# Linear attention and the output mix as one program, and five single PSUM banks for the down projection

### What is the reference?

```python
def head_norm(o, center):
    if center:
        o = o - jnp.mean(o, -1, keepdims=True)
    return o * lax.rsqrt(jnp.mean(o * o, -1, keepdims=True) + NORM_EPS)

# layer 0: mixer = concat(MLA attention, retention); layer 1: concat(GLA, windowed attention)
y = head_norm(o, True) * norm_g;  r = y * silu(rg)          # retention (GLA: center=False)
S_new, o = linear_chunk_step(S, q, k, v, g)                 # per chunk, causal, state S (64 x dv)
m = concat([a, r], -1) @ w_out                              # "mix", 1024 -> 1024
x = layer_norm(DN_ALPHA * x + m)
u = x @ w_up;  c = causal_conv3(u);  a, b = split(c)        # D_FF = 2816
x = layer_norm(DN_ALPHA * x + (silu(a) * b) @ w_down)
```

### What was edited?

1. The linear part and the trunk share one block, so no barrier stands between them; explicit semaphores order what they share.
2. The last head norm of each layer is done in two pieces, tiles 0 to 4 (EARLY) inside the linear part's last steps, tiles 5 to 8 (LATE) inside the trunk.
3. Mix weight blocks 0 to 3 are loaded, and 0 to 2 rounded to hi, in the linear part; buffers are laid out anew so that this memory is free, and hi and lo of one block lie together.
4. In the FFN loop the down projection uses banks 3 to 7 in turn, half a tile (128 x 512) each, and VectorE adds half a tile at a time.
5. Scores, key-value products and (layer 1) state products use zero-padded operands of 128 rows and 128 columns; the column order of q and k is swapped.
6. In the last mix tile the halves are interleaved by weight block, with transposes of tile 7 of the layer norm's output in its middle.

```diff
+    down_bank = lambda n: 3 + n % 5
             def down(j, par):
...
-                for t in range(NT):
-                    ge(pe, ad, 9 * j + max(t - 1, 0) + 1)
-                    for half in range(2):
-                        last = half_down(PS[:, 3 + 2 * ((t + par) % 2) + half, :], (gh[:, par], gl[:, par]), (dhi[:, par], dlo[:, par]), t, half, True, True)
-                    last.then_inc(dm, 1)
+                for n in range(HALVES):
+                    ge(pe, ad, HALVES * j + max(n - 4, 0) + 1)
+                    half_down(PS[:, down_bank(n), :], (gh[:, par], gl[:, par]), (dhi[:, par], dlo[:, par]), n // 2, n % 2, True, True).then_inc(dm, 1)
...
-            def add(j, t, par):
-                dve.wait_ge(dm, 9 * j + t + 2)
-                b = 3 + 2 * ((t + par) % 2)
-                nc.vector.tensor_tensor(XM[:, t, :], XM[:, t, :], flat(b, b + 2), ALU.add).then_inc(ad, 1)
+            def add(j, n):
+                dve.wait_ge(dm, HALVES * j + n + 2)
+                x = XM[:, n // 2, n % 2 * 512:n % 2 * 512 + 512]
+                nc.vector.tensor_tensor(x, x, PS[:, down_bank(n), :], ALU.add).then_inc(ad, 1)
...
# scores and key-value products of the linear part
-                    r = slice(64 * h, 64 * h + 64)
-                    last = nc.tensor.matmul(PS[:, 3 + h, 0:P], QK[r, n % 3, 1, :], QK[r, n % 3, 0, :], start=True, stop=True)
+                    last = nc.tensor.matmul(PS[:, 3 + h, 0:P], QK[:, n % 3, 1 + h, :], QK[:, n % 3, 0, :], start=True, stop=True)
-                kt = qk[:, n % 3, DK:2 * DK]
+                kt = qk[:, n % 3, 0:P]
-                    nc.tensor.matmul(PS[0:DK, 6, 0:P], kt, values(n), start=True, stop=True).then_inc(kv, 1)
+                    nc.tensor.matmul(PS[:, 6, 0:P], kt, values(n), start=True, stop=True).then_inc(kv, 1)
# ScalarE, steps of the linear part (layer 0: one copy became three)
+                    nc.scalar.activation(QK[0:DK, n % 3, 0, :], qT, ACT.Copy)
                     if ret:
-                        nc.scalar.activation(QK[:, n % 3], PS[:, 2, 0:2 * P].rearrange("p (q n) -> p q n", q=2), ACT.Copy).then_inc(qkT, 1)
+                        nc.scalar.activation(QK[64:P, n % 3, 2, :], PS[64:P, 2, 0:P], ACT.Copy)
+                    nc.scalar.activation(QK[0:64, n % 3, 1, :], PS[0:64, 2, 0:P], ACT.Copy).then_inc(qkT, 1)
...
+                if s == TILES:
+                    finish_stats(TURNS - 1, EARLY)
+                if s == TILES + 1:
...
+                    X.make_hi(act, 0)
+                if s == TILES + 2:
+                    X.make_hi(act, 1)
+                    X.make_hi(act, 2)
# VectorE, last steps of the linear part
-            for part in (centre, spread, gate):
-                part(TURNS - 1)
+                if s == TILES - 1:
+                    centre(TURNS - 1, EARLY)
+                if s == TILES:
+                    spread(TURNS - 1, EARLY)
+                if s == TILES + 1:
+                    gate(TURNS - 1, EARLY, TURNS - 1)
# trunk, TensorE
             def mix_t(t):
+                pe.wait_ge(L.td, L.norms - 1 if t < 5 else L.norms)
# trunk, ScalarE
             mix_hi(0)
-            for k in range(KD):
-                act.wait_ge(mld[k % 4], 16 * (k // 4 + 1))
-                nc.scalar.activation(mwh[:, :, k, :], ring[:, k % 4, :].rearrange("p (h n) -> p h n", h=2), ACT.Copy).then_inc(mwd, 1)
+            act.wait_ge(L.pv, NT * 4)
+            act.wait_ge(L.s1r, 4)
+            m.make_hi(act, 3)
+            L.finish_stats()
+            m.make_hi(act, 4)
+            m.make_hi(act, 5)
+            act.wait_ge(L.td, L.norms)
+            m.make_hi(act, 6)
+            m.make_hi(act, 7)
# trunk, VectorE
             mix_lo(0)
-            for k in range(1, KD, 2):
...
+            m.make_lo(dve, nc.vector, 1, m.mwv)
+            L.norm_late(0)
+            m.make_lo(dve, nc.vector, 3, m.mwv)
+            L.norm_late(1)
+            m.make_lo(dve, nc.vector, 5, m.mwv)
+            m.make_lo(dve, nc.vector, 7, m.mwv)
# build
-        run(phase_linear, True)
-        run(phase_trunk, 0)
+        X = MixWeights(c, 0, aligned())
+        with nc.Block() as block:
+            phase_trunk(c, block, 0, X, phase_linear(c, block, True, X))
```

More of the change, by code:

```diff
@@ L781, in _, with __init__, at, raw @@
             nc.vector.tensor_copy(c.XM[:, TP, 0:512], PS[:, 0, :])
-def phase_linear(c, ret, G=None):
+class MixWeights:
+    def __init__(self, c, layer, base):
+        self.c, self.layer, self.base, self.size = c, layer, base, 96256
+        tag = f"tk{layer}_"
+        self.ring = self.at(tag + "mix_wraw", 0, [P, 4, D])
+        self.w = self.at(tag + "mix_w", 16384, [P, KD, 2, 2, 512], R)
+        self.mld = [c.sem(f"{tag}mw_loaded{s}") for s in range(4)]
+        self.mwd, self.mwp, self.mwv = (c.sem(tag + n) for n in ("mw_hi", "mw_lo_pool", "mw_lo_dve"))
+    def at(self, name, offset, shape, dt=F):
+        assert offset % 32 == 0 and offset + 4 * int(np.prod(shape[1:])) <= self.size, name
+        return self.c.nc.alloc_sbuf_tensor_at(name, shape, dt, offset=self.base + offset)
+    def raw(self, k):
+        return self.ring[:, k % 4, :].rearrange("p (h n) -> p h n", h=2)
+    def load(self, sp, k):
+        if k >= 4:
+            sp.wait_ge((self.mwp, self.mwv)[k % 2], (k - 4) // 2 + 1)
+        sp.dma_start(self.ring[:, k % 4, :], self.c.A[f"w_out{self.layer}"][k]).then_inc(self.mld[k % 4], 16)
+    def make_hi(self, act, k):
+        act.wait_ge(self.mld[k % 4], 16 * (k // 4 + 1))
+        self.c.nc.scalar.activation(self.w[:, k, 0], self.raw(k), ACT.Copy).then_inc(self.mwd, 1)
+    def make_lo(self, eng, ops, k, done):
+        eng.wait_ge(self.mwd, k + 1)
+        ops.tensor_tensor(self.w[:, k, 1], self.raw(k), self.w[:, k, 0].bitcast(F), ALU.subtract).then_inc(done, 1)
+def phase_linear(c, block, ret, X, G=None):
     nc, A, PS = c.nc, c.A, c.PS
@@ L823, in phase_linear @@
     else:
-        Sc = c.sb("gla_sc", [DK, 2, P])
+        Sc = c.sb("gla_sc", [P, 2, P])
+    S = c.sb(tag + "_state", [DK, 3, P])
+    sg = c.sb(tag + "_gate", [P, 2, NT, P])
+    squares = c.sb(tag + "_squares", [P, NT * P])
+    st = c.sb(tag + "_stat", [P, NT * HH])
+    nrm = c.sb(tag + "_normw", [P, 512])
+    SN = c.sb(tag + "_s1", [DK, NB, P])
     names = ("consts", "projected", "chunk_used", "qk_ready", "vg_ready", "transposed", "qkT_ready", "scored", "pT_ready", "kv_done", "state_ready",
@@ L831, in phase_linear @@
     tris = c.masks[:, c.at["TRIS"]:c.at["TRIS"] + P]
-    with nc.Block() as block:
+    EARLY, LATE = range(0, 5), range(5, NT)
+    out = Bag()
+    out.td, out.orr, out.pv, out.s1r, out.outs, out.out1, out.norms = td, orr, pv, s1r, outs, out1, TURNS + 1
+    if True:
         @block.sync
@@ L852, in _ @@
                 else:
-                    sp.dma_start(S0[:], A["state_gla"][:, i].rearrange("b k v -> k b v")).then_inc(s0l, 16)
+                    sp.dma_start(S0[0:DK], A["state_gla"][:, i].rearrange("b k v -> k b v")).then_inc(s0l, 16)
                 if i + 1 < TURNS:
                     w.load(sp, i + 1)
+                else:
+                    sp.wait_ge(prj, TILES)
+                    sp.wait_ge(qkr, TILES)
+                    for k in range(4):
+                        X.load(sp, k)
                 sp.wait_ge(sr, 9 * i + 9)
@@ L876, in _ @@
             nc.gpsimd.memset(vz[:], 0.0)
+            nc.gpsimd.memset(QK[:], 0.0)
+            if not ret:
+                nc.gpsimd.memset(Sc[:], 0.0)
             nc.gpsimd.memset(Qm[:], 0.0).then_inc(qz, 1)
@@ L932, in scores @@
                     for g in range(2):
-                        last = nc.tensor.matmul(PS[0:DK, 6 + g, :], kt, vm[:, 4 * g:4 * g + 4, :].rearrange("p b v -> p (b v)"),
+                        last = nc.tensor.matmul(PS[:, 6 + g, :], kt, vm[:, 4 * g:4 * g + 4, :].rearrange("p b v -> p (b v)"),
                                                 start=True, stop=True)
@@ L977, in make_hi, with finish_stats @@
                     w.make_hi(act, i, (k,))
[L979 to L983, removed]
+            def finish_stats(part, tiles):
+                s = st[:, HH * tiles[0]:HH * (tiles[-1] + 1)]
+                act.wait_ge(sti, part + 1)
+                nc.scalar.activation(s, s, ACT.Ln).then_inc(ach, 1)
+                act.wait_ge(ach, part + 1)
+                nc.scalar.activation(s, s, ACT.Exp, scale=-0.5).then_inc(sto, 1)
+            out.finish_stats = lambda: finish_stats(TURNS, LATE)
             act.wait_ge(qz, 1)
@@ L1075, in mask_and_state @@
                     link(nc.vector.tensor_tensor(SN[:].rearrange("p b v -> p (b v)"), PS[0:DK, 6:8, :].rearrange("p b n -> p (b n)"),
-                                                 S0[:].rearrange("p b v -> p (b v)"), ALU.add))
+                                                 S0[0:DK].rearrange("p b v -> p (b v)"), ALU.add))
                     if i + 1 < TURNS:
@@ L1104, in spread, with heads @@
-            def spread(i):
```

(173 more changed lines are left out.)

69 lines of the change are left out of this document (21 added, 48 removed).

### What does the profiler show before the change?

The page is one execution under the profiler, slowest core; times in us unless marked ns, Lnnn a source line. Parts: engine busy times, 40 slices in busy tenths (PEclk is TensorE's granted clock), DMA queues, the critical chain, the costliest instruction groups (busy, mean ns, idle before and its releaser), DMA issues. The chain is left out here.

```text
span 3261.9 us, 41395 instructions
## 1 busy us (share of the span) xinstructions
PE 3040.5 (93%) x15759; PEld 2593.9 (80%) x15759; DVE 1633.5 (50%) x2252; ACT 1009.5 (31%) x1921; POOL 808.5 (25%) x685
## 2 busy tenths in 40 slices
PE   8799789996999999999995998997999999999996
PEld 6455467775799888999984897885889999998894
DVE  3466224565444555554547442444545445555547
ACT  4344121222332322232233453333332322222232
POOL 1245011112232222233323100101132333223233
PEclk9999899998999999999997998998999999999998
DMA  2100431103111111111111101113111111111111
GB/s 104 35 7 7 154 119 27 40 21 117 48 46 45 39 45 39 39 39 40 44 32 69 58 11 38 37 33 108 39 57 39 39 40 44 45 39 40 44 33 70
DMA packets 71877, 160.45 MB, mean 49 GB/s; under 512 B 19194, under 2 KB 33675, under 8 KB 70708
## 3 DMA queue, kind: packets, MB, share of 16 engines
q1 hardware_dynamic: 70612, 150.51, 14.7%
q0 software_dynamic: 1152, 8.39, 0.7%
HBM read 144.42 MB, written 15.11 MB: 49 GB/s over the span
## 5 line engine op out<-in xcount | busy, mean ns | idle before, releaser
L124 PE MATMUL psum<-xT_hi,tk_whi 128*128 128x384 f32 x2112 | 712.5, 337 | 2.7 <-POOL tk_wlo L1825 1.5
L125 PE MATMUL psum<-xT_lo,tk_whi 128*128 128x384 f32 x2112 | 711.7, 337 | 0.0
L126 PE MATMUL psum<-xT_hi,tk_wlo 128*128 128x384 f32 x2112 | 711.6, 337 | 0.0
L2175 DVE TENSOR_TENSOR x_or_mix<-x_or_mix,psum 128x1024 f32<-128x1024 f32 x342 | 417.9, 1222 | 331.1 <-PE psum L126 330.8
L124 PEld LDWEIGHTS psum<-xT_hi,tk_whi 128*128 128x128 f32 x2112 | 396.7, 188 | 6.0 <-ACT tk_u L2039 4.0
L125 PEld LDWEIGHTS psum<-xT_lo,tk_whi 128*128 128x128 f32 x2112 | 396.6, 188 | 1.8
L126 PEld LDWEIGHTS psum<-xT_hi,tk_wlo 128*128 128x128 f32 x2112 | 396.5, 188 | 0.0
L2160 DVE SCALAR_TENSOR_TENSOR tk_c<-tk_u,tk_cw,tk_c 128x1168 f32<-128x1168 f32 x88 | 126.5, 1438 | 423.9 <-ACT tk_c L2047 423.9
L124 PE MATMUL psum<-tk_dhi,tk_gh 128*128 128x512 f32 x756 | 317.8, 420 | 10.4 <-DVE x_or_mix L2180 8.8
L125 PE MATMUL psum<-tk_dlo,tk_gh 128*128 128x512 f32 x756 | 299.2, 396 | 0.0
L126 PE MATMUL psum<-tk_dhi,tk_gl 128*128 128x512 f32 x756 | 297.4, 393 | 0.0
(11 more groups left out here) (361 smaller groups left out, 5245.3 us busy)
## 6 DMA issues: line engine op xcount, KB each, us to landing
tk_wraw<-in_w_up SPq DMA_DIRECT2D x88, 512.0 KB, 3.6
tk_draw<-in_w_down SPq DMA_DIRECT2D x44, 512.0 KB, 3.6
x_or_mix<-in_c_ckvT SPq DMA_DIRECT2D x8, 1024.0 KB, 5.6
s_ckv<-in_c_ckv POOLq DMA_DIRECT2D x8, 1024.0 KB, 5.1
retw_raw<-in_w_ret SPq DMA_DIRECT2D x32, 256.0 KB, 3.6
tk_mix_wraw<-in_w_out SPq DMA_DIRECT2D x16, 512.0 KB, 4.8
glaw_raw<-in_w_gla SPq DMA_DIRECT2D x32, 192.0 KB, 3.3
x_or_mix<-in_xT SPq DMA_DIRECT2D x9, 512.0 KB, 9.9
```

Source lines behind the costliest of these rows:

```text
L124: nc.tensor.matmul(out, a[0], b[0], start=first, stop=False)
L125: nc.tensor.matmul(out, a[0], b[1], start=False, stop=False)
L126: return nc.tensor.matmul(out, a[1], b[0], start=False, stop=last)
L2175: nc.vector.tensor_tensor(XM[:, t, :], XM[:, t, :], flat(b, b + 2), ALU.add).then_inc(ad, 1)
```

### What were the times without the change?

| what | value |
| --- | --- |
| time, median of 3 runs | 3266.03 us (3262.28 to 3267.2) |
| the profiled execution | 3263.73 us, span 3261.9 us |
| TensorE busy | 3040.5 us (93%), 15759 matmuls |
| VectorE busy | 1633.5 us (50%) |
| ScalarE busy | 1009.5 us (31%) |
| GpSimd busy | 808.5 us (25%) |
| mean granted TensorE clock | 0.968 |

### Did it help?

Change in run time: -2.6%.

The changed kernel takes 3179.57 us (median of four runs, 3176.17 to 3189.66) against 3266.38 us before: ratio 0.9742, 95% interval 0.9716 to 0.9767, or 86.8 us less. The profiled execution took 3176.3 us, its span is 3174.5 us.

The account below looks back on a forecast made before the run. TensorE was taken to bound the kernel nearly everywhere. Savings of 25 us (down projection), 24 (boundaries), 4 (last mix tile) and 12 (weight forms) summed to 65 us, giving a forecast of 3200 us, range 3176 to 3228.

Parts of the forecast that it names:

- The down projection waits for VectorE to empty a pair of banks: FFN loop: TensorE loses 0.10 us in seven tiles of each of 38 steps; removing this wait gains 25 us.
- The slack of five single banks absorbs the add: FFN loop's down projection: five single banks give four halves of slack, where two pairs give one tile.
- The predicted bound: Down projection: with 18 halves per step, even half adds of 0.84 us each would be absorbed.
- A change of form costs about 0.1 us: Small products of the linear part: two to four form changes in each of 72 tiles, about 12 us gained.
- The boundaries give 24 us: The two boundaries from linear part to trunk: 24 of 42.6 us of TensorE waits for barrier, norm and mix weights go.
- the reordered last mix tile 4: Last mix tile: reordering it saves about 4 us more.
- Slower if half adds take 1.2 us: Down projection: VectorE paces it, about 17 us instead of 13.3; 140 us lost against 40 gained, 3366 us; slower 0.03.

### Why was the prediction right in its direction, and where its terms missed?

The time, 3179.57 us, lies in the range given (3176 to 3228), 20.4 us under the centre of 3200. The main cause of the gain is the down projection: with pairs of PSUM banks put back alone, and everything else as changed, the kernel took 3225.48 us and each of the 38 steps of the two FFN loops 1.10 us more, 41.7 us of the 86.8. The second is the uniform weight forms, 26.7 us by the trace when they alone are undone. The third is the two boundaries, 16.5 us.

1. *The down projection waits for VectorE to empty a pair of banks.* Right, and shown: the waits of weight loads for that add, 72.5 us before, are absent after and 64.5 us with pairs back. Mis-sized: taken as 25 us, measured 41.7. The term took 0.23 us as the free pace of a 512-column matmul and let only seven of nine tiles lose 0.10 us. The free pace was 0.227 us, so a tile lost 0.12; the matmuls between two waits were slower too (median interval 0.232 us); and the up projection behind lost another 0.106 us a step. Matmul by matmul the loss does not sit in every tile: every second tile of a step starts late, and the intervals before and behind its first matmul are about 0.31 and 0.335 us, four such pairs in a step.

2. *The slack of five single banks absorbs the add.* It did, but four did as well: with four single banks a step took the same 12.283 + 24.963 us. What matters is that a bank is handed back after a 0.688 us add instead of a 1.22 us one. The predicted bound, that half adds of up to 0.84 us are absorbed, was not put to the test, as the adds took 0.688.

3. *A change of form costs about 0.1 us, some 12 us in all.* Right in kind, less than half in size; the term's own factors (0.1 us, two to four changes, 72 tiles) give 14 to 29 us, and it was taken down to 12 with no row to say why. With the old 64-row operands and the 64-column product put back alone, the kernel took 3206.69 us, and the projections span 3.5 us more in layer 0 and 23.2 in layer 1; the stretches between the projections, where the small products are, took 5.5 and 23.5 us more. The price had been read from one place in layer 0, where it holds (two changes cost 0.17 us; the median time between two tiles' projections fell from 1.88 to 1.71 us). In layer 1 a tile alternates four times between 64 and 128 rows and loses 0.72 us, 0.18 us for each change: with products of only two passes each, full-size neighbours slow down as well. The Trainium skill, "TensorEngine Tiling (Array Packing)", section "Key Properties", says that changing the tiling mode drains TensorE. The traces agree in so far as products of 128 rows took 0.42 instead of 0.23 us to the next start when their neighbours had 64 rows; no row names the mode itself.

4. *The boundaries give 24 us, the reordered last mix tile 4.* Too much: 16.5 us measured for all of it, from the last projection matmul of the linear part to the last mix matmul in both layers. The first mix matmul did start 12.6 and 10.4 us sooner after the last projection (32.1 to 19.5 us in layer 0, 27.9 to 17.5 in layer 1), 23.0 us in sum, close to the 24 forecast. But 6.5 us were given back behind it: from first to last mix matmul it took 122.8 instead of 117.9 us in layer 0 and 124.4 instead of 122.8 in layer 1. The step that failed is that the gain of the start was carried through to the end of the stage.

   Waiting explains little of what was given back: inside the mix TensorE stood idle for 11.2 us in the two layers together, 10.5 before. The longest of these waits, 3.3 us, is for weight block 4, whose rounding stands behind the late norm on ScalarE; before, the longest in the same layer was 2.8. The matmuls themselves were slower. At full clock they followed each other every 0.2334 instead of 0.2294 us, about 3.4 us over the two mixes. And the granted clock stood at its lower level, 1.2 GHz, for 26.2 us of the two mixes instead of 14.7, with a matmul every 0.427 us there; 15 more intervals at that pace make about 3 us, an estimate. In both kernels the clock fell behind the last projection, while TensorE had only scattered small products and waits. Before, 33.1 us at the lower level passed ahead of the first mix matmul, where TensorE mostly waited; after, 8.0. So part of the time saved at the start was time in which the low clock had cost little.

   The reordered last mix tile shows no gain: its 48 matmuls span 13.08 and 13.06 us from first to last start, 13.06 and 12.97 before, and from there to the first down matmul TensorE stood idle for 9.4 us in the two layers, 9.1 before. No run put this order back alone. In layer 0 the time from last projection to last output product grew from 11.0 to 13.4 us; the early norm's VectorE work lies there, but no run took it away, so this link is not shown.

5. *Slower if half adds take 1.2 us.* They took 0.688 us, back to back, just the 0.68 us that TensorE needs for a half.

The sum came out low because two terms were far too small (25 for 41.7, 12 for 26.7) and only one was too high (28 for 16.5). That the time still lies in the range, 3.6 us above its lower end, is in part luck: with the 28 us at the boundaries it would have fallen below. The remainder is a change of pace. The up projection gained 5.5 us that nothing tried here explains. The projections of the linear part became slower: at full clock their matmuls follow each other every 0.2340 instead of 0.2302 us in layer 0 and every 0.1811 instead of 0.1774 in layer 1, about 3 us each. For the same reason layer 1's projections with the old forms in the new kernel span 223.0 us where they spanned 218.7 before: about 2.3 of the 4.3 us are pace (0.1802 us there), and most of the rest a clock that stayed at its lower level for 9.4 us of the stretch instead of 4.0; the small products cost the same 68.6 us in both.

### What carries over to other kernels?

When TensorE looks 100% busy in a loop, read the waits of its weight loads as well: here 72.5 us of waiting for PSUM stood there, and nothing in the matmuls' own waits; removing it gave 41.7 us. Hand PSUM back in units as small as one bank before adding banks. Pad small products to the shape of their neighbours when they stand between them, and price a change of shape in the stage where it happens, not in a similar one. When a start is moved forward, follow it to the end of its stage: here 6.5 of 23.0 us were lost again on the way.

### What did the runs show of the hardware that was not expected?

Matmuls of one form do not have one pace. In the changed kernel the 384-column up projections follow each other every 0.1735 us on average (0.1752 before), while 384-column projections of layer 1's linear part went from 0.1774 to 0.1811 and 512-column mix matmuls from 0.2294 to 0.2334. (These averages leave out gaps of 0.29 us and more.) In all six kernels of the experiments the mix shows 0.2334 to 0.2338 again, so there the pace goes with the kernel, not with the run. Addresses of the operands are a guess; no run here changed them alone.

They cannot be the whole of it, since one kernel can have two paces. With pairs of banks put back, the 144 matmuls of an up projection take 24.96 us in 28 of 36 loop steps and 25.44 us in 8, without a wait inside: the intervals repeat 173, 173, 174 ns in a quick step and 174, 179 ns in a slow one, within a nanosecond and from its start to its end. Before, it was 25.15 us in 28 steps and 25.44 in 8; with single banks it is 24.96 in all. What sends a step into the one or the other stays open.

A 64-row product also slows the 128-row product beside it: between two products of 64 rows the key-value product took 0.42 us to the next start, between two of 128 rows 0.22 to 0.23.
